# Attention steps taken in pairs: the two key/value heads of a block on the two halves of the TensorE array

**Profile.** How to read it: one execution, slowest core, us unless ns; L and a number is a source line. 1 busy time by engine, 2 the same in 40 slices (tenths; PEclk the granted TensorE clock), 3 DMA queues, 4 the chain that set the end, 5 groups by cost and what they waited for, 6 DMA issues and landing times.

```text
span 2706.0 us, 39679 instructions
## 1 busy us (share of the span) xinstructions
PE 2569.1 (95%) x15074; PEld 2452.0 (91%) x15074; DVE 1288.9 (48%) x1803; ACT 877.0 (32%) x1559; POOL 282.7 (10%) x386
## 2 busy tenths in 40 slices
PE   5999888999999999999899799899999999999998
PEld 4999887999999999999789455698999999999998
DVE  7566546432342333343766889436333333333432
ACT  3554523421331331222443455324313312311211
POOL 2011233000000000002320133221000000000000
PEclk7999889999999999999999889999999999999999
DMA  3111110111111111111251300011111111111112
GB/s 108 40 40 39 39 39 25 54 37 49 47 39 47 47 41 45 47 43 43 46 78 32 118 1 1 16 39 39 43 43 48 43 41 54 39 41 53 39 43 81
DMA packets 220401, 121.96 MB, mean 45 GB/s; under 512 B 22429, under 2 KB 217949, under 8 KB 220220
## 3 DMA queue, kind: packets, MB, share of 16 engines
q1 hardware_dynamic: 218068, 117.19, 14.8%
q10 hardware_dynamic: 2196, 3.74, 1.2%
q0 software_dynamic: 64, 0.05, 0.0%
HBM read 112.31 MB, written 10.55 MB: 45 GB/s over the span
## 4 chain that ended last, share of the span: by engine, by line
PE 79%; DVE 12%; issue 4%; ACT 3%; DMA 2%; POOL 1%; SPq 0%; ACTq 0%; DVEq 0%; POOLq 0%
PE ps L640 25%; PE ps L642 25%; PE ps L641 25%; DVE stat L1761 1%; DMA raw<-in_w_q 1%; PE ps L910 1%; DVE stat L1748 1%; DVE rstd L1409 1%; DVE nlo L1440 1%; DVE convin L1432 1%; DVE y L1432 1%; DVE pb L1739 1%; PE ps L952 1%; DVE wlo L1404 1%; PE ps L813 0%
## 5 line engine op out<-in xcount | busy, mean ns | idle before, releaser
L640 PE MATMUL ps<-nhi,whi 128*128 128x384 f32 (+1 forms) x3312 | 1096.0, 331 | 65.9 <-POOL nlo L1858 26.8
L642 PE MATMUL ps<-nhi,wlo 128*128 128x384 f32 (+1 forms) x3312 | 1086.2, 328 | 0.0
L641 PE MATMUL ps<-nlo,whi 128*128 128x384 f32 (+1 forms) x3312 | 1085.7, 328 | 0.0
L640 PEld LDWEIGHTS ps<-nhi,whi 128*128 128x128 f32 x3312 | 626.5, 189 | 85.2 <-issue 70.7
L641 PEld LDWEIGHTS ps<-nlo,whi 128*128 128x128 f32 x3312 | 627.0, 189 | 1.6 <-issue 0.2
L642 PEld LDWEIGHTS ps<-nhi,wlo 128*128 128x128 f32 x3312 | 626.4, 189 | 0.0
L1404 DVE TENSOR_TENSOR wlo<-raw,whi 128x1024 fp32r<-128x1024 f32 (+2 forms) x220 | 244.9, 1114 | 623.4 <-ACT whi L1019 623.3
L642 PE MATMUL ps<-hhi,wlo 128*128 128x384 f32 (+1 forms) x1152 | 375.9, 326 | 0.0
L640 PE MATMUL ps<-hhi,whi 128*128 128x384 f32 (+1 forms) x1152 | 375.8, 326 | 0.0
L641 PE MATMUL ps<-hlo,whi 128*128 128x384 f32 (+1 forms) x1152 | 375.6, 326 | 0.0
L1019 ACT ACTIVATE whi<-raw 128x1024 fp32r<-128x1024 f32 (+2 forms) x220 | 208.3, 947 | 448.9 <-PE ps L642 439.7
(11 more groups left out here) (242 smaller groups left out, 2188.3 us busy)
## 6 DMA issues: line engine op xcount, KB each, us to landing
raw<-in_f_w_up SPq DMA_DIRECT2D x96, 512.0 KB, 3.8
raw<-in_f_w_down SPq DMA_DIRECT2D x64, 384.0 KB, 3.5
raw<-in_a_w_in SPq DMA_DIRECT2D x16, 512.0 KB, 4.0
xrows<-in_x_prompt SPq DMA_DIRECT2D x8, 512.0 KB, 6.5
raw<-in_a_w_out SPq DMA_DIRECT2D x8, 512.0 KB, 4.1
raw<-in_w_q SPq DMA_DIRECT2D x16, 256.0 KB, 3.7
raw<-in_w_o SPq DMA_DIRECT2D x32, 128.0 KB, 2.9
strip<-strip_sb ACTq DMA_DIRECT2D x1, 3072.0 KB, 33.9
```

The source lines that it names most:

```text
L640: pe.matmul(out, whi[s][:, w], mhi[:, k, chunk(c)], start=(k == 0), stop=False)
L641: pe.matmul(out, whi[s][:, w], mlo[:, k, chunk(c)], start=False, stop=False)
L642: last = pe.matmul(out, wlo[s][:, w], mhi[:, k, chunk(c)], start=False, stop=(k == nk - 1))
```

**Old kernel.**

| what | value |
|---|---|
| median of three runs | 2708.27 us |
| profiled execution, span | 2706.0 us; its time stands beside the three runs as this span alone |
| mean granted TensorE clock | 0.973 |
| TensorE busy | 2569.1 us (95%) |
| VectorE busy | 1288.9 us (48%) |
| ScalarE busy | 877.0 us (32%) |
| GpSimd busy | 282.7 us (10%) |
| attention, first scores to last take-out | 1504.8 to 1713.7 us |
| attention, VectorE busy in 1550 to 1600, 1600 to 1650, 1650 to 1700 us | 43.79, 46.25, 43.38 us of 50 |
| the same stretches, TensorE busy | 47.66, 47.75, 45.59 us of 50 |
| the same stretches, granted TensorE clock | 0.86, 0.93, 0.90 |

**Reference program.**

```python
def sink_softmax(scores, sinks):
    s = sinks.astype(jnp.float32)[:, :, None]
    m = jnp.maximum(jnp.max(scores, axis=-1), s)
    p = jnp.exp(scores - m[..., None])
    denom = jnp.sum(p, axis=-1) + jnp.exp(s - m)
    return p / denom[..., None]

def swa_prompt(q, k, v, sinks, rel_bias):
    ...
    scores = jnp.einsum('bnqkgd,bnskd->bnkgqs', qb, kb,
                        preferred_element_type=jnp.float32) * (HEAD_DIM ** -0.5)
    ...
    scores = jnp.where(valid[None, :, None, None], scores + rel_bias_heads(rel_bias, dist), NEG_INF)
    probs = sink_softmax(scores, sinks.reshape(N_KV_HEADS, GROUP))
    out = jnp.einsum('bnkgqs,bnskd->bnqkgd', probs.astype(v.dtype), vb)
```

**Modification.** The steps are reordered so that the two heads `e` of one block follow each other, and TensorE works on a pair at a time: scores of the two heads alternate between the row halves of the array, and value products alternate between its column halves (their outputs are on the partition halves `h0`). The decode step of a pair still does one head after the other. A second `pt` buffer is laid over `ck`, banks are chosen by `e` instead of by the parity of the step, and the waits of TensorE count pairs. VectorE and ScalarE keep their order of work within the new list of steps.

```diff
@@ -158,6 +158,7 @@
         top[0] = reg_n
         bias = take("bias", [P, HEADS, 2 * WIN], F32)
         sbias = take("sbias", [P, KV_HEADS, LS], F32)
+        ck_pt = at("ck_pt", [P, 2, 512], F32, top[0])
         ck = take("ck", [P, DEC_B, 256], F32)
         kct = take("kct", [P, 2, DEC_B * WIN], F32)
         cv = take("cv", [P, DEC_B, 256], F32)
@@ -165,7 +166,7 @@
 
         pb = [take("pb0", [P, 4, 2 * WIN], F32), take("pb1", [P, 4, 2 * WIN], F32),
               y[:, 0:8 * WIN].rearrange("p (j s) -> p j s", j=4)]
-        pt = take("pt", [P, 2, 512], F32)
+        pts = [take("pt", [P, 2, 512], F32), ck_pt]
         kvrow = take("kvrow", [P, 3, 256], F32)
         assert top[0] <= reg_h
         yrows = at("yrows", [P, 9, D], F32, reg_n)
@@ -357,7 +358,7 @@
 
 
 
-        steps = [(a, e, b) for a in range(2) for e in range(2) for b in range(NB + 1)]
+        steps = [(a, e, b) for a in range(2) for b in range(NB + 1) for e in range(2)]
         NSTEP = len(steps)
 
         STATE0 = [0, 8, 14]
@@ -894,32 +895,39 @@
             pe.wait_ge(prep_dve, len(jobs) // 2)
             pe.wait_ge(hnorm, 2 + KD // 2)
 
-            def scores(i):
-                a, e, b = steps[i]
-                h0 = HD * e
-                if i == NSTEP // 2:
+            def scores(p):
+
+                a, _, b = steps[2 * p]
+                if p == NSTEP // 4:
                     pe.wait_ge(hnorm, 2 + KD)
                 if b == NB:
                     pe.wait_ge(qs_ready, a + 1)
-                if i >= 2:
-                    pe.wait_ge(sc_read, i - 1)
+                if p >= 1:
+                    pe.wait_ge(sc_read, 2 * p)
+                last = [None, None]
                 if b < NB:
                     k0 = 0 if b > 0 else WIN
                     for j in range(4):
-                        out = ps[:, 2 * (i % 2) + j // 2, (j % 2) * 256 + k0:(j % 2) * 256 + 256]
-                        last = pe.matmul(out, qz[h0:h0 + HD, 4 * a + j, b * WIN:(b + 1) * WIN],
-                                         kf[h0:h0 + HD, a, (b - 1) * WIN + k0:(b + 1) * WIN], start=True, stop=True)
+                        for e in range(2):
+                            h0 = HD * e
+                            out = ps[:, 2 * e + j // 2, (j % 2) * 256 + k0:(j % 2) * 256 + 256]
+                            last[e] = pe.matmul(out, qz[h0:h0 + HD, 4 * a + j, b * WIN:(b + 1) * WIN],
+                                                kf[h0:h0 + HD, a, (b - 1) * WIN + k0:(b + 1) * WIN],
+                                                start=True, stop=True)
                 else:
-                    for r in range(DEC_B):
-                        new = ds(SEQ + r * DEC_T, DEC_T)
-                        q = convin[h0:h0 + HD, ds(256 * a + 32 * r, 32)]
-                        o0 = 32 * (r % 4)
-                        c0 = LS * (r // 4)
-                        pe.matmul(ps[o0:o0 + 32, 2 * (i % 2), c0:c0 + WIN], q, kct[h0:h0 + HD, a, r * WIN:(r + 1) * WIN],
-                                  start=True, stop=True)
-                        last = pe.matmul(ps[o0:o0 + 32, 2 * (i % 2), c0 + WIN:c0 + LS], q, kf[h0:h0 + HD, a, new],
-                                         start=True, stop=True)
-                last.then_inc(sc_ready, 1)
+                    for e in range(2):
+                        h0 = HD * e
+                        for r in range(DEC_B):
+                            new = ds(SEQ + r * DEC_T, DEC_T)
+                            q = convin[h0:h0 + HD, ds(256 * a + 32 * r, 32)]
+                            o0 = 32 * (r % 4)
+                            c0 = LS * (r // 4)
+                            pe.matmul(ps[o0:o0 + 32, 2 * e, c0:c0 + WIN], q, kct[h0:h0 + HD, a, r * WIN:(r + 1) * WIN],
+                                      start=True, stop=True)
+                            last[e] = pe.matmul(ps[o0:o0 + 32, 2 * e, c0 + WIN:c0 + LS], q, kf[h0:h0 + HD, a, new],
+                                                start=True, stop=True)
+                for e in range(2):
+                    last[e].then_inc(sc_ready, 1)
 
             def transposes(i):
                 a, e, b = steps[i]
@@ -939,39 +947,44 @@
                                             ident[:, :])
                 last.then_inc(pt_ready, 1)
 
-            def values(i):
-                a, e, b = steps[i]
-                h0, g = HD * e, 2 * a + e
-                out = 6 + i % 2
-                pe.wait_ge(pt_copied, i + 1)
-                if i >= 2:
-                    pe.wait_ge(o_copied, i - 1)
-                col = ds(g * HD, HD)
+            def values(p):
+
+                a, _, b = steps[2 * p]
+                pe.wait_ge(pt_copied, 2 * p + 2)
+                if p >= 1:
+                    pe.wait_ge(o_copied, 2 * p)
+                last = [None, None]
                 if b < NB:
                     for h in range(0 if b > 0 else 1, 2):
-                        last = pe.matmul(ps[h0:h0 + HD, out, :], vt[:, b - 1 + h, col], pt[:, h, :],
-                                         start=(h == 0 or b == 0), stop=(h == 1))
+                        for e in range(2):
+                            h0, g = HD * e, 2 * a + e
+                            last[e] = pe.matmul(ps[h0:h0 + HD, 6 + e, :], vt[:, b - 1 + h, ds(g * HD, HD)], pts[e][:, h, :],
+                                                start=(h == 0 or b == 0), stop=(h == 1))
                 else:
                     pe.wait_ge(cv_in, 16)
                     pe.wait_ge(vnew_in, 16 * DEC_B)
-                    for r in range(DEC_B):
-                        c0 = 32 * r
-                        pe.matmul(ps[h0:h0 + HD, out, c0:c0 + 32], cv[:, r, col], pt[:, 0, c0:c0 + 32],
-                                  start=True, stop=False)
-                        last = pe.matmul(ps[h0:h0 + HD, out, c0:c0 + 32], vnew[:, r, col], pt[0:DEC_T, 1, c0:c0 + 32],
-                                         start=False, stop=True)
-                last.then_inc(o_ready, 1)
+                    for e in range(2):
+                        h0, g = HD * e, 2 * a + e
+                        col = ds(g * HD, HD)
+                        for r in range(DEC_B):
+                            c0 = 32 * r
+                            pe.matmul(ps[h0:h0 + HD, 6 + e, c0:c0 + 32], cv[:, r, col], pts[e][:, 0, c0:c0 + 32],
+                                      start=True, stop=False)
+                            last[e] = pe.matmul(ps[h0:h0 + HD, 6 + e, c0:c0 + 32], vnew[:, r, col],
+                                                pts[e][0:DEC_T, 1, c0:c0 + 32], start=False, stop=True)
+                for e in range(2):
+                    last[e].then_inc(o_ready, 1)
 
 
             scores(0)
-            scores(1)
-            for i in range(NSTEP):
-                if i + 2 < NSTEP:
-                    scores(i + 2)
-                if i >= 1:
-                    values(i - 1)
-                transposes(i)
-            values(NSTEP - 1)
+            for p in range(NSTEP // 2):
+                if p + 1 < NSTEP // 2:
+                    scores(p + 1)
+                if p >= 1:
+                    values(p - 1)
+                transposes(2 * p)
+                transposes(2 * p + 1)
+            values(NSTEP // 2 - 1)
             pe.wait_ge(sc_read, NSTEP)
             pe.wait_ge(pt_copied, NSTEP)
             pe.wait_ge(o_copied, NSTEP)
@@ -1351,8 +1364,9 @@
                     exps(i + 1)
 
                 act.wait_ge(pt_ready, i + 1)
-                if i >= 1:
-                    act.wait_ge(o_ready, i)
+                if i >= 2:
+                    act.wait_ge(o_ready, i - 1)
+                pt = pts[e]
                 if b < NB:
                     if b > 0:
                         act.activation(pt[:, 0, :], ps[:, 4, :], ACT.Copy)
@@ -1724,15 +1738,15 @@
                 dve.wait_ge(sc_ready, i + 1)
                 if i >= NPB:
                     dve.wait_ge(pt_ready, i - NPB + 1)
-                if i % (NB + 1) == 0:
+                if b == 0:
                     dve.wait_ge(bias_in[g], 16)
-                if i == NB:
+                if i == 2 * NB:
                     dve.wait_ge(sbias_in, 16 * 16)
                 if i == 2:
                     dve.wait_ge(hmean, 3 * (2 + KD))
                 if b < NB:
                     m, k0 = 4, (0 if b > 0 else WIN)
-                    sc = ps[:, 2 * (i % 2):2 * (i % 2) + 2, :].rearrange("p a (j s) -> p (a j) s", j=2)[:, :, k0:]
+                    sc = ps[:, 2 * e:2 * e + 2, :].rearrange("p a (j s) -> p (a j) s", j=2)[:, :, k0:]
                     w = pb[i % NPB][:, :, k0:]
                     bs = bias[:, 4 * g:4 * g + 4, k0:]
                     sk = sinkb[:, 4 * g:4 * g + 4]
@@ -1741,7 +1755,7 @@
                     m = 2
                     w = pb[i % NPB][:, :, :].rearrange("p a b -> p (a b)")[:, 0:2 * LS].rearrange("p (h s) -> p h s", h=2)
                     for h in range(2):
```

(4 more changed lines are left out.)

**Predicted.** VectorE was taken to bound the kernel around the change. Chain +20 us, decode values about +4, lower clock about +10, less at most 8 of score waits: +26 us, 2734 us, range 2702 to 2772.

**Outcome.** The edit cost 1.0% of the run time.

| | us |
|---|---|
| before, median of 4 runs | 2709.01 (2707.6 to 2717.51) |
| changed, median of 4 runs | 2739.80 (2739.2 to 2740.51) |
| ratio, 95% interval | 1.0103 (1.0083 to 1.0124) |
| changed, profiled execution: its own time, its span | 2739.2, 2737.4 |

The kernel is slower by 30.8 us. Nearly all of that lies in attention: the last take-out ends 29.9 us later than before (it starts at 1743.12 instead of 1713.25 us), and attention begins 1 us later.

A forecast was written before the change was run, and what follows sets the result against it.

The forecast's parts named there:

- VectorE bounds the steady steps, so TensorE's saving shortens nothing: Steady attention steps: VectorE reads scores every 5.29 us without idle time, so TensorE's saving does not by itself shorten a step.
- Overlap on array halves halves the passes, bar one slot: TensorE, per pair: 9 slots of 0.24 us, 2.2 us for scores instead of 4.0; 5 of 0.47, 2.4 for values instead of 3.9.
- A new chain of scores, values and take-out binds VectorE: Full pairs: VectorE waits for values queued behind the next scores; 12.0 us a pair against 10.6, +20 us over 14 pairs.
- TensorE falls to the lower clock in two or three pairs: Full pairs with TensorE idle nearly half the time: lower clock costs 4 to 5 us more each, about +10 us.
- Decode values of two heads in series: End of attention: the decode values of two heads run one after the other, about +4 us.
- up to 8 us of waits for scores given back: VectorE's waits for scores, 11.7 us in the kernel before: at most 8 us of them saved.
- The strongest way to the other side: Attention pairs: values come before VectorE needs them, slow-clock score waits go, 2690 us; faster by over 0.5% given 0.12.

**Why the prediction was right in direction, near in total by luck, and wrong in the sizes of its terms.**

The kernel became 30.8 us slower. The main cause: scores and values of a pair now stand in series between VectorE's read of the second head's scores and its next read, and TensorE, idle for some 4.4 us in nearly every pair, runs them mostly at its lower clock level. A full pair took 12.9 us (mean of 11 pairs) where VectorE alone needs 10.83. With the take-out one step later, so that VectorE does not wait for the values, the kernel took 2713.5 us instead of 2739.8; with two unused matmuls in TensorE's idle time it took 2719.2; with both 2715.2, no better than the later take-out alone.

- *VectorE bounds the steady steps, so TensorE's saving shortens nothing.* Right. Scores and values of a pair fell from 7.8 to 3.9 us at the higher level and no pair became shorter than the 10.84 us of before.
- *Overlap on array halves halves the passes, bar one slot.* Right, and somewhat better than said. The prediction's 9 and 5 slots, 2.2 us for scores and 2.4 for values, were the author's estimate; no run shows the one slot over the half of 16 and of 8 passes. The two halves of the values start together, 20 ns apart at most over the 60 records of each half in the changed kernel, and the products of both heads take what those of one took alone: 2.00 us for scores against 1.99, and 1.93 for values in both (with the unused matmuls, from 1650.73 and 1652.66 us; before).
- *A new chain of scores, values and take-out binds VectorE: 12.0 us a pair against 10.6, +20 us over 14 pairs.* The mechanism was right, the size three to five times too large. With the clock held up by the unused matmuls the steady pair took 11.31 us against 10.83, 0.48 us, or about 7 us over 14 pairs; by whole kernels, 2719.2 us with these matmuls less 2715.2 with them and the later take-out gives 4 us. What was off is TensorE's part of the chain, 3.9 us rather than 4.9. The step of 5.29 us that was read is the shorter of two (the kernel before has steps of 5.29 us for one head and of 5.55, 1580.52 to 1586.07, for the other), but that lengthens the chain and VectorE's own pair alike and leaves their difference as it is.
- *TensorE falls to the lower clock in two or three pairs, +10 us.* This is the step that missed. It fell in every full pair: scores of a pair took 3.4 to 3.8 us in 12 of the 14 and 2.5 and 2.9 us in the other two, against 2.00 at the higher level. The granted clock was 0.77 over the stretches of full steps, and keeping TensorE busy gave 20.6 us back. It was put down as a side term and is the larger one. It counts only because the chain puts TensorE's time in front of VectorE: in the kernel with the later take-out a pair with scores of 3.51 us was as short, 10.84 us, as one with scores of 2.00. The stretch of the kernel before from which the prediction took the lower level, granted 0.63, had TensorE busy for all of its 10 us; it showed what the lower level costs, not that idle time leads to it.
- *Decode values of two heads in series, +4 us at the end; up to 8 us of waits for scores given back.* The waits for scores did nearly vanish (11.7 to 0.8 us), but those for decode values rose by more, from 4.4 to 19.0 us, as two decode steps stand together and the last 32 short products (64 records) took 11.2 us at the lower level (1731.88 to 1743.1). With the new order of steps alone and everything else as before they rose to 14.7 us, and that kernel was 5.6 us slower than before.
- *The strongest way to the other side: the values come early enough and the waits for scores go, 2690 us.* The values did not come early enough: VectorE waited for full values 15 times, 29.5 us. The 11.7 us of waits for scores alone would have given about 2697.

Taken off one after the other, the clock is worth 20.6 us (2739.8 to 2719.2), the chain at the higher clock 4 us (to 2715.2), and about 6 us are left over the kernel before. That the three add up follows from how they were taken and proves nothing; the check is that the order of steps by itself, in a kernel of its own, cost 5.6. Without the chain the clock is worth nothing, so the 20.6 us belong to both. The predicted total of 26 us was near by luck: the chain was put at 20 for 4 to 7, the clock at 10 for 21, and the decode values and the waits given back at -4 together, where the new order of steps cost 5.6 by itself.

In the full steps idle time of 4.4 us a pair went with a clock of 0.77, extra matmuls in it with 0.93. The share of busy time alone does not tell the clock, though: in the kernel with the new order alone it was 0.66 in 1600 to 1650 us with TensorE busy for 49.91 of 50 us, where two decode steps of short products stand together.

**What to carry to other kernels.**

When an engine that does not bound the stage is sped up, look first at what the new grouping makes the bounding engine wait for: here one copy of the output, placed one step too early, put 3.9 to 6.6 us of TensorE work into VectorE's loop, and moving it a step later took 26 of the 31 us away. Price TensorE's work on such a chain at both clock levels, since the speed-up itself creates idle time, and here the clock fell with it, from 0.86 to 0.77 in 1550 to 1600 us. And sum the bounding engine's period over several steps of the trace, not one: steps of 5.29 and 5.55 us stood in turn here.

**What the runs showed of the hardware.**

- Queued values of one array half did not hold back those of the other. With all of the first head's values ahead of the second's in the program, both heads' records still started 10 ns apart (1682.47 and 1682.48 us), and the records of a head followed each other as fast as when they alternated (0.91 us from the first to the second, at the lower clock level). For scores, 8 records a head, the overlap without alternation was partial: 5.65 us against 3.79 at the lower level.
- Short value products (32 columns) gained nothing from the column halves: two records came every 0.23 us at the higher level and every 0.35 at the lower, with one head after the other or with the heads changing after every two products. Products of 512 columns overlapped fully, 8 records of two heads in 1.93 us where 4 of one head had taken 1.93.
- Two unused matmuls a pair in TensorE's idle time made the changed kernel 20.6 us faster: the granted clock rose from 0.77 to 0.93, and the scores of a steady pair took 2.00 us instead of up to 3.79.
